# A mixture-of-experts decoder layer in float32: the 16 smallest experts in half-height blocks, five weight pieces unsplit, and a SwiGLU with fewer instructions

## The chip, the core and the metric

The kernel runs on one core of one Trainium2 chip, as one program. The metric is the device time of one launch in microseconds. All times below come from runs on the chip or from the hardware profile of one execution.

## The reference, cut to what matters

One layer of a hybrid decoder on 512 tokens of width 1024 in float32: a dense part (input projection, differential attention, a convolution branch, an output projection), then a mixture of experts, then a gated per-layer embedding and a norm. The change lies in the mixture of experts:

```python
logits = (xt @ w_router + b_router)               # 512 tokens, 32 experts
top_val, top_idx = lax.top_k(logits, TOP_K)       # TOP_K = 4
gates = jax.nn.softmax(top_val, axis=-1)
...
def expert_block(args):                           # rows: the tokens of one expert
    e, rows = args
    xb = xt[rows]
    gu = xb @ w_gu[e] + b_gu[e]                   # 1024 x 2048
    gate = jnp.minimum(gu[:, ::2], SWIGLU_LIMIT)  # 7.0
    lin = jnp.clip(gu[:, 1::2], -SWIGLU_LIMIT, SWIGLU_LIMIT)
    glu = gate * jax.nn.sigmoid(gate * SWIGLU_ALPHA)
    return ((lin + 1.0) * glu) @ w_down[e] + b_down[e]   # 1024 x 1024
```

Each output row is weighted by its token's gate and added to the token's row. Every expert has 3072 rows of 1024 weights, 12.58 MB; all 32 are read once, 403 MB. With the given inputs the router sends to the 32 experts, in rising order, 10, 13, 16, 19, 19, 23, 25, 26, 29, 30, 37, 43, 43, 52, 53, 57, 64, 67, 69, 71, 72, 80, 86, 86, 90, 92, 97, 101, 105, 140, 156 and 177 tokens. So in blocks of 128 tokens there are 35 blocks, since three experts need two.

## The kernel before

**Numbers in two parts.** A matmul on operands of the type fp32r is fast but rounds them. So each operand is split: a high part, the value rounded to fp32r, and a low part, the rest. A product is then three matmuls: high by high, low by high, high by low. The weights of an expert come as 24 pieces of 128 rows by 1024 columns; for each piece ScalarE writes the high part (`hi`, L866) and VectorE the low part (`lo`, L1243). For pieces 0 to 7 and 8 to 15 (the two halves of the gate-and-up matrix) and 16 to 23 (the down matrix) TensorE then runs 2 x 3 matmuls of 512 columns each, with the tokens as the stationary operand: 6 in a piece, 144 in a block, and 4 more for the bias (`gate_up`, `down`; every matmul is recorded on L1316).

**One block.** A block is 128 tokens of one expert. GpSimd gathers the rows of x by an indirect DMA (L617) two blocks ahead; TensorE transposes them (`turn_x`, L1559), ScalarE and VectorE split them (L852, L1232). After each half of gate-and-up, VectorE and ScalarE do the SwiGLU (`swiglu`, L1255 to L1265, and the sigmoid L870), TensorE transposes the result (`turn_h`, L1584), and it is split too (L874, L1249). ScalarE copies the block's output with its gates (`results_out`, L844) early in the next block, and GpSimd adds it to the rows of `sum_rows` in HBM by an indirect DMA (`scatter_before`, L599).

**Order and buffers.** Each engine has its instructions in a fixed order, written by hand, and they meet at semaphores. The high and low parts of six pieces fit (`w_hi`, `w_lo`, NB = 6): ScalarE may write piece p once TensorE has used piece p - 6 (`piece_used`). The raw weights lie in a ring of six slots of 4 pieces, 2 MB each, together exactly one expert. SyncE loads slot c of the next expert as soon as VectorE has made the low parts of that slot in the last block of the present expert (`lo_ready`, L503, L504). TensorE, VectorE and GpSimd loop over all blocks (35); ScalarE has one loop over experts and one over their blocks.

**Before the loop.** The routing is computed on VectorE in one chain of small instructions (L1138 to L1211), each waiting for the one before: counts, the first block of each expert, the place of each token, one-hot matrices; TensorE turns these into tables (`from_tab`, `to_tab`, `gate_tab`). Then come 8 additions of the down bias (`base`, L1216), the store of `sum_rows` (L566) and the first x.

## Time and profile before

| what | value |
|---|---|
| median of 3 runs | 1858.21 us (1853.12 to 1859.21) |
| profiled execution | 1854.08 us, of it span 1852.3 us |
| mean granted TensorE clock | 0.972 of full speed |
| TensorE, VectorE, ScalarE, GpSimd busy | 1714.6, 1538.5, 1190.5, 224.3 us |
| HBM read, written | 464.54 MB, 26.21 MB |

A busy TensorE is not one at its peak, since its matmuls overlap in the records. More is told by what each engine waited for, by the rhythm of the blocks, and by how many bytes moved in a stretch. The record of one instruction is longer than the distance to the next of its kind where they are pipelined; the distance is what counts for an engine's throughput.

### The profile page before, as it was taken

The page shows a single profiled execution, that of the slowest core. Times are in us where ns is not written, and L with a number is a line of the kernel's source. Part 1 is how long each engine was busy: PE and PEld are TensorE (multiplying, and loading weights), DVE is VectorE, ACT ScalarE, POOL GpSimd, SP SyncE. Part 2 cuts the span into 40 slices and gives each one's busy share as a digit, 9 for nine tenths or more (in the row PEclk, how much of TensorE's full clock was granted, in tenths as well). Part 3 has the DMA queues.
Part 4 walks back from the last instruction along what each step waited for, and adds up shares of the span by engine and source line. Part 5 has one row for each costly group of instructions (what it writes and reads, how often), then busy time and mean ns, then how long its engine had stood idle before and what let it go on. Part 6 is the DMA issues. An engine that isn't in the chain of part 4 may idle for free.

```text
span 1852.3 us, 24476 instructions
## 1 busy us (share of the span) xinstructions
PE 1714.6 (93%) x7602; PEld 1358.8 (73%) x7602; DVE 1538.5 (83%) x1759; ACT 1190.5 (64%) x1440; POOL 224.3 (12%) x242
## 2 busy tenths in 40 slices
PE   6999779995999999999999999999999999999967
PEld 5877557553777777777777777777777777777746
DVE  3598574326999999999999999999999999999843
ACT  4322564121777787777777877777777777777652
POOL 0000000001211111121111111211111111111100
PEclk9999888995999999999999999999999999999989
DMA  8112111733999999949999395799999999999621
GB/s 304 46 46 91 46 46 69 256 122 126 331 361 380 366 364 364 377 138 326 363 378 370 104 352 202 273 365 369 374 367 362 367 378 366 363 368 374 248 57 46
DMA packets 133569, 491.13 MB, mean 265 GB/s; under 512 B 6692, under 2 KB 7332, under 8 KB 133478
## 3 DMA queue, kind: packets, MB, share of 16 engines
q1 hardware_dynamic: 121110, 445.02, 63.4%
q0 software_dynamic: 11856, 43.52, 9.0%
q10 hardware_dynamic: 576, 2.23, 0.4%
q8 instruction: 16, 0.26, 0.1%
q14 instruction: 11, 0.09, 0.0%
HBM read 464.54 MB, written 26.21 MB: 265 GB/s over the span
## 4 chain that ended last, share of the span: by engine, by line
PE 58%; DVE 23%; issue 13%; ACT 4%; DMA 1%; DVEq 0%; POOL 0%; SPq 0%; POOLq 0%; ACTq 0%
PE ps L1316 55%; DVE UTr L1243 8%; DVE X L1260 3%; DVE X L1255 2%; DVE R1r L1243 2%; DVE X L1256 2%; ACT R2r L866 2%; PE ps L1559 2%; DVE X L1265 1%; DVE Xr L1249 1%; PE ps L1584 1%; DMA X<-in_x 0%; DMA sum_rows<-X 0%; DVE mx L1049 0%; ACT ringr L896 0%
## 5 line engine op out<-in xcount | busy, mean ns | idle before, releaser
L1243 DVE TENSOR_TENSOR UTr<-ring,R2r 128x1024 fp32r<-128x1024 f32 x560 | 653.7, 1219 | 47.2 <-ACT R2r L866 38.1
L1316 PE MATMUL ps<-R2r,R4r 128*128 128x512 f32 x1960 | 638.9, 396 | 6.2 <-DVE UTr L1243 6.2
L866 ACT ACTIVATE R2r<-ring 128x1024 fp32r<-128x1024 f32 x560 | 573.3, 1056 | 89.9 <-PE ps L1316 88.1
L1316 PE MATMUL ps<-UTr,R4r 128*128 128x512 f32 x1120 | 437.9, 391 | 0.0
L1316 PEld LDWEIGHTS ps<-R2r,R4r 128*128 128x128 f32 x1960 | 366.1, 188 | 91.5 <-DVE Xr L1249 11.2
L1316 PE MATMUL ps<-R1r,R4r 128*128 128x512 f32 x1400 | 386.4, 390 | 0.0
L1243 DVE TENSOR_TENSOR R1r<-ring,R1r 128x1024 fp32r<-128x1024 f32 x280 | 333.0, 1220 | 7.3
L866 ACT ACTIVATE R1r<-ring 128x1024 fp32r<-128x1024 f32 x280 | 287.6, 1051 | 31.0 <-PE ps L1316 31.0
L1316 PEld LDWEIGHTS ps<-R1r,R4r 128*128 128x128 f32 x1400 | 262.8, 188 | 55.4
L1316 PEld LDWEIGHTS ps<-UTr,R4r 128*128 128x128 f32 x1120 | 210.6, 188 | 45.4
L609 POOL CAST sel_c<-sel_tab 128x128 fp32r x35 | 86.0, 2457 | 654.1 <-PE ps L1316 654.1
L870 ACT ACTIVATE X<-X 128x512 f32<-128x512 f32 x70 | 44.2, 632 | 153.7 <-DVE X L1255 153.7
L1316 PE MATMUL ps<-UTr,ringr 128*128 128x512 f32 x512 | 126.7, 400 | 5.3 <-DVE ringr L974 4.3
L1316 PEld LDWEIGHTS ps<-UTr,ringr 128*128 128x128 f32 x512 | 97.0, 192 | 30.9 <-issue 9.7
L974 DVE TENSOR_TENSOR ringr<-ring,ringr 128x1024 fp32r<-128x1024 f32 (+1 forms) x52 | 54.1, 1055 | 71.7 <-ACT ringr L676 71.7
L1316 PE MATMUL ps<-R2r,Xr 128*128 128x512 f32 x280 | 109.4, 391 | 0.0
L1316 PE MATMUL ps<-R1r,Xr 128*128 128x512 f32 x280 | 109.3, 390 | 0.0
L1316 PE MATMUL ps<-ringr 128*128 128x512 f32 x352 | 91.8, 390 | 0.0
L599 POOL DMA_INDIRECT sum_rows<-R,to_c x36 | 57.8, 1605 | 248.6 <-ACT R L844 248.6
L1584 PE MATMUL ps<-ident,X 128*128 128x128 f32 x280 | 43.1, 276 | 41.5 <-DVE X L1265 41.5
L993 DVE SCALAR_TENSOR_TENSOR R<-R,cvec 128x512 f32<-128x512 f32 x120 | 80.9, 741 | 0.0
L1316 PEld LDWEIGHTS ps<-ringr 128*128 128x128 f32 x352 | 65.9, 188 | 14.2 <-issue 0.5
(232 smaller groups left out, 1591.0 us busy)
## 6 DMA issues: line engine op xcount, KB each, us to landing
ring<-in_w_gate_up SPq DMA_DIRECT2D x128, 2048.0 KB, 12.5
ring<-in_w_down SPq DMA_DIRECT2D x64, 2048.0 KB, 10.2
ring<-in_w_in SPq DMA_DIRECT2D x9, 2048.0 KB, 8.6
ring<-in_w_o SPq DMA_DIRECT2D x2, 2048.0 KB, 8.0
ring<-in_w_ple_gate SPq DMA_DIRECT2D x2, 2048.0 KB, 11.6
X<-in_x SPq DMA_DIRECT2D x4, 512.0 KB, 6.9
ring<-in_w_attn_out SPq DMA_DIRECT2D x1, 2048.0 KB, 7.8
ring<-in_w_conv_out SPq DMA_DIRECT2D x1, 2048.0 KB, 7.7
```

The lines of the kernel that those rows point to most:

```text
L599: nc.gpsimd.indirect_dma_start(out=sum_rows[:, :], out_offset=bass.IndirectOffsetOnAxis(ap=to_c[:, 0:1], axis=0), in_=y_sb, in_offset=None ...
L609: nc.gpsimd.tensor_copy(sel_c[:, :], sel_tab[:, bass.ds(b + 1, 1)].to_broadcast([P, P]))\
L866: nc.scalar.activation(w_hi[p % NB], raw_piece(p), ACT.Copy).then_inc(hi_ready, 1)
L870: nc.scalar.activation(sig_b, gate_b, ACT.Sigmoid, scale=ALPHA).then_inc(sig_ready, 1)
L974: last = nc.vector.tensor_tensor(flat(d_lo[n % 2][:, to], k), w, flat(d_hi[n % 2][:, to], k).bitcast(F32), ALU.subtract)
L993: nc.vector.scalar_tensor_tensor(conv[:, t, :], z[:, t, j:j + S], cvec[:, t, j:j + 1], conv[:, t, :], ALU.mult, ALU.add).then_inc(conv_tap, 1)
L1243: nc.vector.tensor_tensor(w_lo[p % NB], raw_piece(p), w_hi[p % NB].bitcast(F32), ALU.subtract).then_inc(lo_ready, 1)
L1255: nc.vector.tensor_scalar(gate_b, g2[:, 0, :], LIMIT, None, ALU.min).then_inc(gate_ready, 1)
L1256: nc.vector.tensor_scalar(lin_b, g2[:, 1, :], LIMIT, -LIMIT, ALU.min, ALU.max)\
L1260: nc.vector.scalar_tensor_tensor(lin_b, lin_b, 1.0, gate_b, ALU.add, ALU.mult)\
L1316: return nc.tensor.matmul(o, a, b, start=start, stop=stop, **kw)
L1584: last = nc.tensor.transpose(ps[:, 4 + ch, k * BT:(k + 1) * BT], h_tok[:, k * P:(k + 1) * P], ident[:, :])
```

## The change

**Two kinds of block.** The experts are ranked by their token counts on the chip (expert 0 is always first). The 16 with the fewest work in blocks of 64 tokens, the other 16 in blocks of 128 as before, and the order of work is small, large, small, large, both in rising size. With these inputs that gives 16 small blocks and 19 large ones; the three experts of two blocks are the 28th, 30th and 32nd in the order. SyncE, ScalarE, VectorE and TensorE loop over the 16 pairs and read the block numbers of each pair from a table (`packi`).

**In a small block** the gathered rows 64 to 127 repeat the 64 tokens, and the stationary operand holds the high parts of the 64 tokens beside their low parts. One matmul with a high weight part and one with a low part replace three; both halves of the result are summed afterwards. For gate-and-up ScalarE copies the upper half to SBUF (`fold_out`) and VectorE adds the lower one (`swiglu_of_sum`); for the down matrix the two halves are scattered one after the other onto the same rows. The scatter is in two DMAs of 64 rows in large blocks too.

**Unsplit pieces.** In small blocks the pieces 3, 7, 13, 17 and 19 (`RAW`) are not split: TensorE multiplies the raw float32 weights, one full float32 matmul of 512 columns for each half of the piece.

**SwiGLU.** The bias of the linear part is raised by 1 ahead of the loop, so the clip goes from 1 - 7 to 1 + 7. The sigmoid is taken of the unclipped gate and limited by the sigmoid's value at the clip. That leaves three VectorE instructions a half in place of four. In large blocks VectorE waits for the sigmoid before it starts on the half.

**Before the loop** the routing has more instructions, and the tables of the order come behind the tables of the tokens.

```diff
+    HB = BT // 2
+    NA = E // 2
+    MAXB = 60
+    RAW = (3, 7, 13, 17, 19)
...
+        x_both = R4r[:, 2048:4096].rearrange("p (k n) -> p k n", k=KD)
+        x_hi, x_lo = x_both[:, :, 0:BT], x_both[:, :, BT:2 * BT]
+        fold_c = R4[0:HB, 4096:5120]
+        h_both = Xr[:, 2048:4096].rearrange("p (k n) -> p k n", k=FT)
+        h_hi, h_lo = h_both[:, :, 0:BT], h_both[:, :, BT:2 * BT]
...
+            def expert_after_small(e):
+
+                first = sp.value_load(starti[0:1, bass.ds(e, 1)], min_val=1, max_val=MAXB - 1)
+                expert = sp.value_load(eidi[0:1, bass.ds(e, 1)], min_val=0, max_val=E - 1)
+                for c in range(SLOTS):
+
+                    sp.wait_ge(piece_used, first * NPB + (c + 1) * PC)
+                    sp.dma_start(chunk_slot(c), expert_chunk(expert, c)).then_inc(ring_in[c], 16)
...
+            with sp.Fori(0, E - 2, 2) as e:
+                expert_after_small(e + 1)
+                expert_after_large(e + 2)
...
+                pool.wait_ge(to_ready, b * 2 + 2)
...
+                                             in_=y_sb[0:HB, :], in_offset=None, compute_op=ALU.add)\
+                    .then_inc(scattered_half, 16)
+                pool.wait_ge(scattered_half, (b + 1) * 16)
+                nc.gpsimd.sem_inc(passed["pool"], 1)
+                nc.gpsimd.indirect_dma_start(out=sum_rows[:, :],
+                                             out_offset=bass.IndirectOffsetOnAxis(ap=to_c[:, 1:2], axis=0),
...
+            def hi(b, e, raw, *pieces_of):
+                for p in pieces_of:
+                    c = p // PC
+                    if p % PC == 0:
+                        act.wait_ge(ring_in[c], (e + (uses[c] + 1)) * 16)
+                    act.wait_ge(piece_used, b * NPB + (p + 1 + NPB - NB))
+                    nc.scalar.activation(w_hi[p % NB], raw_piece(p), ACT.Copy)\
+                        .then_inc(hi_ready, 2 if p + 1 in raw else 1)
...
+            def fold_out(b, ch):
+                act.wait_ge(gu_done, b * GUH + (ch + 1))
+                if ch == 1:
+                    act.wait_ge(lg_ready, b * GUH + 1)
+                nc.scalar.activation(fold_c, ps[HB:BT, 2 * ch:2 * ch + 2, :].rearrange("p a n -> p (a n)"),
+                                     ACT.Copy).then_inc(fold_ready, 1)
...
+            def small_block(b, e):
+                hi(b, e, RAW, 0, 1, 2, 4, 5)
+                results_out(b)
+                hi(b, e, RAW, 6, 8, 9, 10, 11, 12)
+                fold_out(b, 0)
+                hi(b, e, RAW, 14)
+                sig_of_sum(b, 0)
+                hi(b, e, RAW, 15, 16)
+                h_out(b, 0, HB)
+                hi(b, e, RAW, 18, 20)
+                fold_out(b, 1)
+                hi(b, e, RAW, 21)
+                sig_of_sum(b, 1)
+                hi(b, e, RAW, 22)
+                h_out(b, 1, HB)
+                hi(b, e, RAW, 23)
+                x_hi_out(b + 1)
...
+            link(nc.vector.scalar_tensor_tensor(key, cnt, float(E), iota[:, 0:E], ALU.mult, ALU.add))
+            link(nc.vector.memset(key[:, 0:1], -1.0))
+            for a in range(2 * TB - 1):
+                nc.vector.tensor_scalar(big[:, a, :], cnt, float(HB * (a + 1)), None, ALU.is_gt)\
...
-                def swiglu(ch):
-                    dve.wait_ge(gu_done, b * GUH + (ch + 1))
-                    g2 = ps[:, 2 * ch:2 * ch + 2, :].rearrange("p a n -> p (a n)").rearrange("p (n g) -> p g n", g=2)
-                    nc.vector.tensor_scalar(gate_b, g2[:, 0, :], LIMIT, None, ALU.min).then_inc(gate_ready, 1)
-                    nc.vector.tensor_scalar(lin_b, g2[:, 1, :], LIMIT, -LIMIT, ALU.min, ALU.max)\
-                        .then_inc(gu_read, 1)
-                    dve.wait_ge(gate_ready, b * GUH + (ch + 1))
-                    dve.wait_ge(gu_read, b * GUH + (ch + 1 + GUH))
-                    nc.vector.scalar_tensor_tensor(lin_b, lin_b, 1.0, gate_b, ALU.add, ALU.mult)\
-                        .then_inc(lg_ready, 1)
-                    dve.wait_ge(lg_ready, b * GUH + (ch + 1))
-                    dve.wait_ge(sig_ready, b * GUH + (ch + 1))
-                    dve.wait_ge(h_turned, b * GUH + (ch + 2))
-                    nc.vector.tensor_tensor(h_tok, lin_b, sig_b, ALU.mult).then_inc(h_ready, 1)
-
...
+            link(nc.vector.tensor_scalar(small, rank, float(NA), None, ALU.is_lt))
+            link(nc.vector.tensor_scalar(pos, rank, float(NA), float(E - 1), ALU.is_ge, ALU.mult))
+            link(nc.vector.scalar_tensor_tensor(pos, rank, 2.0, pos, ALU.mult, ALU.subtract))
...
+            link(nc.vector.tensor_tensor(ahead, pos.unsqueeze(1).to_broadcast([P, E + 1, E]),
+                                         iota[:, 0:E + 1].unsqueeze(2).to_broadcast([P, E + 1, E]), ALU.is_lt))
+            link(nc.vector.tensor_tensor(ahead, ahead, nblk[:, :].unsqueeze(1).to_broadcast([P, E + 1, E]), ALU.mult))
+            link(nc.vector.tensor_reduce(startp, ahead, AX_X, ALU.add))
+            link(nc.vector.tensor_copy(starti[:, :], startp))
+            link(nc.vector.scalar_tensor_tensor(packf, startp[:, 1:E:2], 128.0, startp[:, 0:E:2], ALU.mult, ALU.add))
+            link(nc.vector.scalar_tensor_tensor(packf, startp[:, 2:E + 1:2], 16384.0, packf, ALU.mult, ALU.add))
+            link(nc.vector.tensor_copy(packi[:, :], packf))
+            link(nc.vector.tensor_tensor(pairs, pos.unsqueeze(1).to_broadcast([P, E, E]),
+                                         iota[:, 0:E].unsqueeze(2).to_broadcast([P, E, E]), ALU.is_equal))
+            link(nc.vector.tensor_tensor(pairs, pairs, iota[:, 0:E].unsqueeze(1).to_broadcast([P, E, E]), ALU.mult))
+            link(nc.vector.tensor_reduce(eidf, pairs, AX_X, ALU.add))
...
+            def lin_clip(b, ch, n, g2):
+                nc.vector.tensor_scalar(lin_b[0:n, :], g2.rearrange("p (n g) -> p g n", g=2)[:, 1, :],
+                                        LIMIT + 1.0, 1.0 - LIMIT, ALU.min, ALU.max)                    .then_inc(lin_ready, 1 if n == HB else 2)
+                dve.wait_ge(lin_ready, b * 2 * GUH + (2 * ch + 2))
+
+            def glu(b, ch, n, g2):
+                nc.vector.scalar_tensor_tensor(lin_b[0:n, :], g2.rearrange("p (n g) -> p g n", g=2)[:, 0, :], LIMIT,
+                                               lin_b[0:n, :], ALU.min, ALU.mult).then_inc(lg_ready, 1)
+                dve.wait_ge(lg_ready, b * GUH + (ch + 1))
+                dve.wait_ge(sig_ready, b * GUH + (ch + 1))
+                dve.wait_ge(h_turned, b * GUH + (ch + 2))
+                nc.vector.scalar_tensor_tensor(h_tok[0:n, :], sig_b[0:n, :], SIG_MAX, lin_b[0:n, :],
+                                               ALU.min, ALU.mult).then_inc(h_ready, 1)
+
+            def swiglu_of_sum(b, ch):
+                dve.wait_ge(fold_ready, b * GUH + (ch + 1))
+                nc.vector.tensor_tensor(fold_c, fold_c, ps[0:HB, 2 * ch:2 * ch + 2, :].rearrange("p a n -> p (a n)"),
+                                        ALU.add).then_inc(lin_ready, 1)
+                dve.wait_ge(lin_ready, b * 2 * GUH + (2 * ch + 1))
+                lin_clip(b, ch, HB, fold_c)
+                glu(b, ch, HB, fold_c)
+
+            def swiglu_of_psum(b, ch):
+                dve.wait_ge(sig_ready, b * GUH + (ch + 1))
+                g2 = ps[:, 2 * ch:2 * ch + 2, :].rearrange("p a n -> p (a n)")
+                lin_clip(b, ch, BT, g2)
+                glu(b, ch, BT, g2)
...
+            def small_block(b):
+                lo(b, RAW, 0, 1, 2, 4, 5, 6, 8, 9, 10, 11, 12)
+                swiglu_of_sum(b, 0)
+                lo(b, RAW, 14, 15)
+                h_lo_out(b, 0, HB)
+                lo(b, RAW, 16, 18, 20)
+                swiglu_of_sum(b, 1)
+                lo(b, RAW, 21, 22)
+                h_lo_out(b, 1, HB)
+                lo(b, RAW, 23)
...
+            def both(o, s, p, js, first, end):
+
+                if p in RAW:
+                    return mm(o, s.bitcast(F32), raw_piece(p)[:, js], first, end)
+                mm(o, s, w_hi[p % NB][:, js], first, False)
+                return mm(o, s, w_lo[p % NB][:, js], False, end)
...
+                gate_up_small(b, 0, range(KD))
+                gate_up_small(b, 1, range(5))
+                turn_h(b, 0, HB)
+                gate_up_small(b, 1, range(5, KD))
+                down_small(b, range(4))
+                turn_h(b, 1, HB)
+                turn_next(b)
+                down_small(b, range(4, FT))
...
+                v = pe.value_load(packi[0:1, bass.ds(i, 1)], min_val=1, max_val=(1 << 21) - 1)
+                with pe.Fori(v & 127, (v >> 7) & 127) as b:
+                    small_block(b)
+                with pe.Fori((v >> 7) & 127, v >> 14) as b:
+                    large_block(b)
```

**Order of VectorE's instructions around the second SwiGLU**, before (`R2r`, `R1r` are high parts, `UTr`, `R1r` low parts, `X` the SwiGLU's tiles):

```order
L1243 TENSOR_TENSOR UTr<-ring,R2r 128x1024
L1255 TENSOR_SCALAR X<-ps 128x512
L1256 TENSOR_SCALAR X<-ps 128x512
L1259 REGISTER_ALU
L1260 SCALAR_TENSOR_TENSOR X<-X 128x512
L1265 TENSOR_TENSOR X<-X 128x512
L1242 REGISTER_ALU
L1243 TENSOR_TENSOR R1r<-ring,R1r 128x1024
```

The same place in a small block after the change:

```order
L1394 TENSOR_TENSOR UTr<-ring,R2r 128x1024
L1420 TENSOR_TENSOR R<-R,ps 64x1024
L1422 REGISTER_ALU
L1405 TENSOR_SCALAR X<-R 64x512
L1407 REGISTER_ALU
L1410 SCALAR_TENSOR_TENSOR X<-R,X 64x512
L1414 REGISTER_ALU
L1415 SCALAR_TENSOR_TENSOR X<-X 64x512
L1393 REGISTER_ALU
L1394 TENSOR_TENSOR UTr<-ring,R2r 128x1024
```

The four instructions of 512 columns have become an addition of 1024 columns and three of 512, all on 64 partitions.

**Order of TensorE's matmuls at the turn of the second half** (`turn_h`, then `turn_x`), before:

```order
L1316 MATMUL ps<-R2r,R4r 128x512
L1316 MATMUL ps<-R2r,Xr 128x512
L1316 MATMUL ps<-UTr,R4r 128x512
L1584 MATMUL ps<-ident,X 128x128 x4
L1632 ISA
L1559 MATMUL ps<-ident,R 128x128 x8
L1612 REGISTER_ALU
L1316 MATMUL ps<-R2r,R4r 128x512
L1316 MATMUL ps<-R2r,Xr 128x512
L1316 MATMUL ps<-UTr,R4r 128x512
```

In a small block after the change:

```order
L1501 MATMUL ps<-ring,Xr 128x512 x2
L1803 REGISTER_ALU
L1501 MATMUL ps<-R2r,Xr 128x512
L1501 MATMUL ps<-UTr,Xr 128x512
L1501 MATMUL ps<-R2r,Xr 128x512
L1501 MATMUL ps<-UTr,Xr 128x512
L1803 REGISTER_ALU
L1501 MATMUL ps<-ring,Xr 128x512 x2
L1766 MATMUL ps<-ident,X 128x64 x4
L1771 ISA
L1744 MATMUL ps<-ident,R 128x128 x8
```

A split piece has four matmuls in place of six, an unsplit one two on the raw ring, and the turn stands one piece later: four pieces are left behind it, not five.

**Order on GpSimd in a block**, before:

```order
L592 COPY gate_c<-gate_tab 128x1
L593 REGISTER_ALU
L593 COPY to_c<-to_tab 128x1
L597 ISA
L599 DMA sum_rows<-R,to_c 640x1024
L609 ISA
L609 COPY sel_c<-sel_tab 128x128
```

and after the change:

```order
L641 COPY gate_c<-gate_tab 128x1
L642 REGISTER_ALU
L642 COPY to_c<-to_tab 64x1
L643 REGISTER_ALU
L643 COPY to_c<-to_upper 64x1
L646 ISA
L649 DMA sum_rows<-R,to_c 640x1024
L655 DMA sum_rows<-R,to_c 640x1024
L665 ISA
L665 COPY sel_c<-sel_tab 128x128
```

The second scatter waits for the landing of the first, and the copy of the selection stands behind both.

## Rows read from the trace of the kernel before

**Rows 1.** The page: its span and busy times.

```profile
span 1852.3 us, 24476 instructions
PE 1714.6 (93%) x7602; PEld 1358.8 (73%) x7602; DVE 1538.5 (83%) x1759; ACT 1190.5 (64%) x1440; POOL 224.3 (12%) x242
```

**Rows 2.** Busy time by stretch: us, busy (count) by engine, clock, DMA share, GB/s.

```profile
651.70:688.66 36.96, 35.83 (x166) 29.27 (x165) 35.27 (x36) 28.53 (x32) 5.80 (x6) 1.00 1.00 370
1000.00:1036.96 36.96, 35.83 (x165) 29.28 (x165) 35.27 (x36) 28.54 (x33) 5.82 (x6) 1.00 0.71 254
```

**Rows 3.** Waits, 640 to 760 us: total, times, longest.

```profile
PE ps L1584 <- DVE X L1265: 4.5, 4, 1.1
SPq L504 <- DVE UTr L1243: 64.4, 12, 7.1
ACT R2r L866 <- PE ps L1316: 8.7, 22, 0.8
```

**Rows 4.** Timeline: start, length, instructions; and one line's instructions (x_hi, one a block).

```profile
1736.96 2.89 PE L1316 MATMUL ps<-R1r,R4r 128*128 128x512 f32 x12
384.78 4.03 PE L1316 MATMUL ps<-ring,R 128*128 128x512 f32 x9
L852 ACT ACTIVATE R4r<-ps x36: 1024/1028/1030, 456.3 to 1753.0; 128x1024 fp32r<-128x1024 f32 x36
```

**Rows 5.** Timeline, the second SwiGLU of one block.

```profile
1004.67 4.62 DVE L1243 TENSOR_TENSOR UTr<-ring,R2r 128x1024 fp32r<-128x1024 f32 x4
1009.21 0.68 DVE L1255 TENSOR_SCALAR X<-ps 128x512 f32<-128x512 f32 x1
1009.81 0.68 DVE L1256 TENSOR_SCALAR X<-ps 128x512 f32<-128x512 f32 x1
1010.52 0.69 DVE L1260 SCALAR_TENSOR_TENSOR X<-X 128x512 f32<-128x512 f32 x1
1011.24 0.69 DVE L1265 TENSOR_TENSOR X<-X 128x512 f32<-128x512 f32 x1
1011.85 2.35 DVE L1243 TENSOR_TENSOR R1r<-ring,R1r 128x1024 fp32r<-128x1024 f32 x2
```

**Rows 6.** Four stretches of one period; and the landings of the expert loads.

```profile
664.00:682.00 18.00, 16.87 (x83) 13.73 (x81) 17.77 (x21) 13.21 (x15) 2.88 (x2) 1.00 1.02 412
652.50:655.50 3.00, 3.00 (x15) 2.47 (x14) 2.64 (x4) 3.00 (x5) 1.55 (x1) 1.00 0.88 311
682.00:684.50 2.50, 2.50 (x12) 1.96 (x11) 1.87 (x3) 1.75 (x2) 1.32 (x3) 1.00 0.86 267
DMA to landing us min/median/max: 7.7/10.9/13.7
```

**Rows 7.** Routing, 421 to 452 us; the last row is a group of the whole run.

```profile
422.99 0.26 DVE L1147 TENSOR_REDUCE nblk<-R 128x32 f32<-128x96 f32 x1
427.78 2.29 DVE L1171 TENSOR_TENSOR UT<-iota,slf 128x2048 f32<-128x2048 f32 x1
433.15 6.68 PE L1316 MATMUL ps<-R,UT 128*128 128x144 f32 x32 [11.54 <-DVE R L1182]
441.63 0.19 DVE L1211 CAST to_tab<-R 128x48 int32<-128x48 f32 x1
449.22 0.69 DVE L1216 TENSOR_TENSOR X<-X,ps 128x512 f32<-128x512 f32 x1 [1.02 <-PE ps L1316]
450.92 0.69 DVE L1216 TENSOR_TENSOR X<-X,ps 128x512 f32<-128x512 f32 x1 [1.02 <-PE ps L1316]
L1049 DVE TENSOR_REDUCE mx<-ps 128x2 f32<-128x1024 f32 x4 | 4.9, 1224 | 0.1
```

**Rows 8.** The last scatter and what reads its rows.

```profile
1762.16 1.62 POOL L599 DMA_INDIRECT sum_rows<-R,to_c  x1 [6.36 <-ACT R L844]
1768.70 1.77 SPq L515 DMA_DIRECT2D X<-sum_rows  x4
1779.02 1.05 ACT L918 ACTIVATE R<-X 128x1024 f32<-128x1024 f32 x1
```

More of the change, by code:

```diff
@@ L1 @@
+import math
 from contextlib import ExitStack
@@ new lines, in _, with turn_h, turn_next @@
+            pe.wait_ge(in_order, 1)
+            def turn_h(b, ch, n):
+                pe.wait_ge(h_ready, b * GUH + (ch + 1))
+                pe.wait_ge(h_split, b * GUH + (ch + 1))
+                nc.tensor.sem_inc(passed["pe"], 1)
+                for k in range(4):
+                    last = nc.tensor.transpose(ps[:, 4 + ch, k * BT:k * BT + n],
+                                               h_tok[0:n, k * P:(k + 1) * P], ident[0:n, 0:n])
+                last.then_inc(h_turned, 1)
+            def turn_next(b):
```

397 lines of the change are left out of this document (239 added, 158 removed).

## The prediction, written before the changed kernel ran

> **What bounds the kernel now.** I read the page first: TensorE and VectorE are both busy for most of the span [rows 1]. Busy time doesn't tell which of them sets the pace, so I took one period of the expert loop by stretches. A block in the middle of a run of one-block experts takes 36.96 us, with TensorE busy 35.83 and VectorE 35.27, and with transfers at 370 GB/s and a share of 1.00. A block of an expert with two blocks, where transfers stop for part of it, also takes 36.96 us [rows 2]. So the loop does not wait for weights. The waits agree: SyncE waits for free slots, ScalarE for TensorE, and TensorE for nothing but the second SwiGLU, 1.1 us a block [rows 3]. The loop is TensorE's. 12 of its split matmuls take 2.89 us, a pitch of (2.89 - 0.39)/11 = 0.227 us; 148 of them are 33.6 us, and transposes and waits the other 3.4. A full float32 matmul is two records at a pitch of 0.43 (4.03 us for nine), 0.86 us together. From the first x_hi to the last, 35 blocks later, 1296.7 us pass [rows 4].
>
> The third resource is the transfers. Each block of a one-block expert moves 12.58 MB of weights and 1.05 MB of gathered and scattered rows. When only weights move it goes at 412 GB/s at a share of 1.02; around the two indirect DMAs lie dips of 3.0 us at 311 and 2.5 us at 267 GB/s, with shares of 0.88 and 0.86 [rows 6]. Transfers are nearly full today, and that is what decides this change.
>
> **Small blocks on the engines.** TensorE: 19 split pieces x 4 + 4 bias matmuls = 80 x 0.227 = 18.2; 5 unsplit pieces x 2 x 0.86 = 8.6; transposes and waits as before 3.4; sum 30.2 us against 36.96. VectorE: from 35.27 go 5 low parts at a pitch of (4.62 - 1.22)/3 = 1.13, so 5.7. The SwiGLU took 2.64 us a half from its first instruction to the next low part; with an addition of 1024 columns (1.2) and three of 512 (2.0) it is 3.3 [rows 5]. With the halved split of h the sum is 35.3 - 5.7 + 1.3 - 0.5 = 30.4 us. ScalarE, 28.5 now [rows 2], loses five casts of 1024 columns and gets two copies of that width, 1.03 each as x_hi [rows 4]: about 25.5, not a bound. The new chain (bias, fold_out, addition, sigmoid beside clip, two products, turn) is about 1.0 + 1.2 + 0.7 + 0.7 + 0.7 + handovers = 4.8 us, and TensorE has five split pieces, 4.5 us, to cover the first one. What is queued behind a VectorE that waits there are the low parts of 14 and 15, and TensorE waits for those. I take 1 us of new wait: a small block left to itself 31 us.
>
> **Large blocks.** VectorE saves one instruction, 0.6 us a half; the sigmoid that it now waits for needs only gu_done and runs while VectorE is still at its low parts. TensorE's wait of 1.1 falls to 0.5: 36.3 us. But a large block behind a small one starts with VectorE only one piece ahead. Fourteen low parts and a SwiGLU, 15.9 + 2.0 = 17.9, then end after TensorE's 12 pieces, 12 x 1.36 + 0.45 = 16.8, and the second half has the like: about 38.5 us. A pair left to itself takes 69.5 to 70 against 73.9.
>
> **The transfers cap this.** Each pair still moves two experts. What can one expert's transfers take at least, where nothing holds them up? Upper end: 36.96, if the dips are part of the indirect DMAs. Lower end: the dips fill up to 412 GB/s, 3.0 x (1 - 311/412) + 2.5 x (1 - 267/412) = 1.6 us, so 35.35. By the shares only 3.0 x 0.14 + 2.5 x 0.16 = 0.8 us are idle: 36.15. That is the nearest reading, and the second scatter DMA of each block adds part of a dip; I take d = 36.4.
>
> In the order of work the first 27 blocks are one-block experts. Loads start when the first slot is free (4.4 us for four pieces, and 2 until data flow), and block 26 (from 0) ends some 6 us after its last chunk has landed: 6.4 + 26 x 36.4 + 6 = 958.8 us. By the engines alone it would be 13 x 70 + 31 = 941, so transfers bind. Before: 27 x 36.96 = 997.9. Gain 39.1. This is more than 26 x 0.56, because the ring begins with one expert in hand, and today that lead is never used. The last eight blocks hold three two-block experts, where transfers rest and catch up: 37.5 + 36.3 + 2 x (31 + 38.5 + 36.3) = 285.4 against 295.7. Gain 10.3. **Loop: -49 us.**
>
> **Ahead of the loop** all is one chain on VectorE, hidden by nothing. Before the tables: five operations of 1024 columns at 1.22 (the reduce row) and their links, 6.3; four more comparisons 0.5; ten operations of 32 columns 2.3, less five that go, 1.1; ten on 16 columns in the slot chain 2.1; wider one-hots 0.8; the table's matmuls at 180 columns for 144, a quarter of 6.68, 1.5: +12.4. Behind the tables, three of 1056, three of 1024, five small and the raised bias: 9.6 before the eight additions of the down bias may start. These were paced by TensorE (1.71 us apart in the second half, for TensorE waits for the bank) and ended 451.6 - 441.8 = 9.8 us after the tables. Now four wait ready and four still come at 1.7: they end 17.9 after. +8.1 [rows 7]. SyncE, GpSimd, ScalarE and TensorE wait for the order tables too, which come before these additions and are covered by them. The extra memset on GpSimd is 0.3. **Start: +21 us.**
>
> **At the end** the last scatter was issued at 1762.16, landed by 1768.7, and its rows were read at 1779.0, when ScalarE was free. A second scatter costs about 6.5 us, of which the 5 of slack beyond the load's landing hide most: **+1.5 us** [rows 8]. Within the loop the second scatter is hidden: even if each takes twice the end's 6.5 us, both are over 26 us after their block's results were copied, and the next copy is due a block later, after 31.
>
> Sum: -49 + 21 + 1.5 = -27 us. Against the profiled execution's own 1854.1 that is 1827; the median of the runs is 4.1 above it, so the forecast is **1831 us**. The chip can tell 0.3%, 5.6 us, from no change.
>
> **A rule that speaks against the change.** The period moves 370 GB/s on average and its weight-only stretch 412 [rows 2, 6]. The Trainium skill, in "DMA: Bandwidth & Descriptors", section "Where 436 GB/s comes from", says that for transfers between HBM and SBUF the HBM side binds, at about 358 GB/s for a core. Estimated by that page, an expert's 13.63 MB would need 38.1 us, and the change would gain nothing in the first 27 blocks. The trace disagrees with it here, where one core runs alone: its block takes 36.96 with the same bytes.
>
> **Rivals.**
> - *Transfers are already full* (chance 0.14). For it: shares of 1.00 over the period, and both dips lie where an indirect DMA is issued, so the second scatter would add another, 0.4 us or more. Then d = 37.3, block 26 ends at 982, the loop gains 26: 1831 + 23 = 1854, about no change. Against: landings stay at 13.7 us at most, so today's loads never fall behind.
> - *Transfers have more room and small blocks flow* (0.14): d = 35.4, and pairs at 69. Block 26 then ends at 933, 26 us earlier: 1805. For it: 412 GB/s in long stretches.
> - *The handshakes of the small block set the pace* (0.14), and it gets slower. If VectorE can't cover the two landings of fold_out (each 1.3 with handover) and the sigmoid, a small block takes 34.5, and the large one behind it, without any lead, 39.5: 74 a pair, as today. The loop gains nothing and the start's 21 stays: 1881. It decides from 72.7 a pair on, where the gain of 16 pairs just pays for the start. For it: VectorE has 30.4 us of work in a block of 31. Against: its waits today are short.
> - *TensorE's clock falls* (0.02). In the loop every row shows a granted clock of 1.00, the 2.4 GHz level [rows 2]. Capped by transfers, TensorE would stand for some 1.2 us at each chunk. Four small blocks at 1.2 GHz, 27 us more each, would cost 80 net: about 1911. The Trainium skill, "TensorE: Matmul & The Clock Gate", section "HAM oscillation", warns of DMA waits between bursts of matmuls; the rows of this loop hold no such wait, so none can bear it out. A slower TensorE would soon have no waits left.
>
> **Numbers.** Forecast case 0.56 (its own range 1818 to 1846), the rivals 0.14, 0.14, 0.14 and 0.02. The range reaches from the second rival to past the first and part of the way to the third: 1804 to 1866. Faster by over 0.3%: 0.56 + 0.14 + a third of the first rival = 0.75; within 0.3%: 0.08; slower: 0.17.
>
> **What would show it.** The interval from the first to the last x_hi should be 1248 us (1296.7 now), the first x_hi at 477. In the first pairs TensorE should run without waits for weights; from about the sixth pair ScalarE's casts at the head of a chunk should wait for the ring DMA, with 375 to 385 GB/s throughout, and landings should grow from 12 to 25 us or more. The last eight blocks should show no waits for the ring. A small block at 31 us, a large one behind it at 38.5. I am wrong in the cap if no cast ever waits for a landing; in the handshakes if TensorE's waits for h_tok and h_split exceed 2 us in a small block; in the start if the tables come later than 454.5.

## The result, and the profile after

The changed kernel takes **1773.22 us** (median of 4 runs, 1771.18 to 1775.45) against 1855.89 (1853.12 to 1859.21): a ratio of 0.9554, 95% interval 0.9538 to 0.9570. The gain is 83 us where 27 were forecast, and the time lies below the forecast range.

The page of the changed kernel: span, busy times, the transfer rate in 40 slices of 44 us, and the chain that ended last.

```profile
span 1769.9 us, 23373 instructions
PE 1619.3 (91%) x6834; PEld 1214.2 (69%) x6835; DVE 1439.6 (81%) x1680; ACT 1128.9 (64%) x1392; POOL 327.6 (19%) x315
GB/s 308 58 28 77 87 48 72 121 156 178 78 363 396 401 396 397 401 396 397 401 397 395 402 401 396 397 401 401 391 402 401 394 219 355 166 342 212 161 55 48
PE 55%; DVE 22%; issue 9%; DMA 8%; ACT 5%; POOL 1%; DVEq 0%; ACTq 0%; SPq 0%; POOLq 0%
```

TensorE's and VectorE's busy times fell by 95 and 99 us [rows 1]. The rate is the surprise: 391 to 402 GB/s in every slice from the 13th to the 32nd, where a block had 370 before [rows 2]. Where the time went is read from the blocks' first splits of x (one an interval, L908; before L852 [rows 4]), in one line's instructions:

```profile
L908 ACT ACTIVATE R4r<-ps x36: 1014/1026/1030, 475.8 to 1668.7; 128x1024 fp32r<-128x1024 f32 x36
```

and from three stretches (columns as in [rows 2]): a pair of blocks, a longer interval, and a block of an expert with two.

```profile
713.50:780.00 66.50, 64.94 (x281) 49.19 (x280) 63.23 (x64) 53.02 (x60) 16.34 (x16) 1.00 1.03 398
1186.44:1224.58 38.14, 33.34 (x151) 26.87 (x152) 34.35 (x35) 28.09 (x33) 17.40 (x8) 1.00 1.03 399
1427.10:1463.18 36.08, 35.86 (x165) 29.27 (x164) 34.17 (x34) 29.25 (x32) 8.80 (x8) 1.00 0.82 292
```

The loop, first split to last, went from 1296.7 to 1192.9 us: -103.8 in the place of -49. It starts 19.5 us later (forecast 21), and the tail behind it is 1.9 longer (forecast 1.5). Most pairs take 32.5 + 34.2 = 66.7 us, a large block behind a large one 36.1. Four intervals stand out, though: 37.2, 38.1, 38.1 and 36.7 us, and in front of some of them one of 33 to 33.8; together they are 16.6 us longer than the others. TensorE's idle time in the 38.1 is 4.8 us, 1.2 in its like. In 500 to 1450 us ScalarE waits for weights twelve times (us in total, times, longest); the kernel before has no such wait there:

```profile
ACT R2r L920 <- DMA ring<-in_w_down: 12.5, 8, 3.1
ACT R1r L920 <- DMA ring<-in_w_down: 2.0, 2, 1.0
ACT R2r L920 <- DMA ring<-in_w_gate_up: 1.0, 2, 0.5
```

The loads that wait for a large block (L541) land so long after their issue, in us; it was 13.7 at most before [rows 6]:

```profile
DMA to landing us min/median/max: 7.9/22.4/26.4
```

So the cap that was forecast is there, but an expert takes less time under it than forecast. Three questions follow. What is the cap, and why was it read wrongly? Which part of the change brings how much? And what are the four long intervals?

### The profile page after: what moved, and what is told of

Its sections match the earlier page's. It is cut to its first block, busy times and chain, and to the rows that moved or that the text cites. A ratio compares the mean times of both kernels' runs of the same rounds, so it can differ in the third digit from the quotient of the medians.

```text
span 1769.9 us, 23373 instructions
## 1 busy us (share of the span) xinstructions
PE 1619.3 (91%) x6834; PEld 1214.2 (69%) x6835; DVE 1439.6 (81%) x1680; ACT 1128.9 (64%) x1392; POOL 327.6 (19%) x315
## 4 chain that ended last, share of the span: by engine, by line
PE 55%; DVE 22%; issue 9%; DMA 8%; ACT 5%; POOL 1%; DVEq 0%; ACTq 0%; SPq 0%; POOLq 0%
PE ps L1501 52%; DVE UTr L1394 8%; DMA ring<-in_w_down 7%; DVE R1r L1394 3%; DVE X L1410 2%; ACT R2r L920 2%; DVE X L1405 2%; PE ps L1744 1%; PE ps L1766 1%; DVE R L1420 1%; DVE Xr L1400 1%; DVE X L1415 1%; ACT X L924 0%; DMA X<-in_x 0%; DVE mx L1145 0%
## 5 line engine op out<-in xcount | busy, mean ns | idle before, releaser
L1394 DVE TENSOR_TENSOR UTr<-ring,R2r 128x1024 fp32r<-128x1024 f32 x496 | 579.9, 1216 | 44.4 <-ACT R2r L920 43.5
L1501 PE MATMUL ps<-R2r,R4r 128*128 128x512 f32 x1200 | 405.1, 399 | 9.4 <-DVE UTr L1394 9.4
L1501 PE MATMUL ps<-UTr,R4r 128*128 128x512 f32 x744 | 292.0, 392 | 0.0
L1501 PEld LDWEIGHTS ps<-R2r,R4r 128*128 128x128 f32 x1200 | 223.6, 189 | 63.5 <-issue 12.7
L1501 PE MATMUL ps<-R1r,R4r 128*128 128x512 f32 x712 | 179.8, 399 | 0.0
L1501 PEld LDWEIGHTS ps<-R1r,R4r 128*128 128x128 f32 x712 | 133.7, 188 | 34.8 <-issue 7.7
L1501 PEld LDWEIGHTS ps<-R1r,Xr 128*128 128x128 f32 x648 | 122.6, 189 | 27.1
L665 POOL CAST sel_c<-sel_tab 128x128 fp32r x35 | 63.5, 1813 | 266.9 <-PE ps L1501 266.9
L655 POOL DMA_INDIRECT sum_rows<-R,to_c x36 | 71.7, 1991 | 221.9 <-DMA sum_rows<-R,to_c 221.9
L1501 PE MATMUL ps<-UTr,Xr 128*128 128x512 f32 x248 | 98.1, 396 | 0.0
L1501 PEld LDWEIGHTS ps<-R2r,Xr 128*128 128x128 f32 x400 | 72.7, 189 | 33.1 <-DVE Xr L1400 16.9
L649 POOL DMA_INDIRECT sum_rows<-R,to_c x36 | 59.3, 1648 | 193.4 <-ACT R L900 193.4
L1501 PE MATMUL ps<-ring,R4r 128*128 128x512 f32 x192 | 91.8, 600 | 0.0
```

Source lines behind the costliest of these rows:

```text
L649: nc.gpsimd.indirect_dma_start(out=sum_rows[:, :], out_offset=bass.IndirectOffsetOnAxis(ap=to_c[:, 0:1], axis=0), in_=y_sb[0:HB, :], in_of ...
L655: nc.gpsimd.indirect_dma_start(out=sum_rows[:, :], out_offset=bass.IndirectOffsetOnAxis(ap=to_c[:, 1:2], axis=0), in_=y_sb[HB:BT, :], in_o ...
L665: nc.gpsimd.tensor_copy(sel_c[:, 0:BT], sel_tab[:, bass.ds(b + 1, 1)].to_broadcast([P, P]))\
L1394: nc.vector.tensor_tensor(w_lo[p % NB], raw_piece(p), w_hi[p % NB].bitcast(F32), ALU.subtract).then_inc(lo_ready, 2 if p + 1 in raw else 1)
L1501: return nc.tensor.matmul(o, a, b, start=start, stop=stop, **kw)
```

## Experiments on the transfers: 370 GB/s was what was asked for

**One scatter in the place of two** (in the changed kernel). The weights came faster beside a scatter than before, and the scatter was the only thing that was new there.

```python
-  in_=y_sb[0:HB, :] ... .then_inc(scattered_half, 16)
-  in_=y_sb[HB:BT, :] ... .then_inc(scattered, 16)
+  in_=y_sb, ... .then_inc(scattered, 16)      # upper rows go to a second copy of the sum
```

> The changed kernel with one 128-row scatter per block in the place of the two of 64 rows; so that no row is named twice in one transfer, rows 64 to 127 are added to a second copy of the sum that nobody reads (that part of the result is left out). What it tells apart is why the weights arrive at 398 GB/s behind the change and at 370 before it. Theory A (a deeper backlog of weight transfers): nothing moves; 395 to 400 GB/s in the blocks where the queue is full, 34.2 us per expert, 1773 us within 4, waits of ScalarE for the ring's down weights 10 to 15 us in sum. Theory B (the split of the scatter): the rate falls back to about 370 GB/s, an expert takes 13.63 MB / 370 = 36.8 us, a pair of single-block experts 73.7 us in the place of 68.0 with its stalls, so about 13 x 5.7 = 74 us more: 1840 to 1850 us, with some 90 us of waits for the ring.

1775.85 us (1775.19 to 1776.96), ratio 0.9559 [0.9543, 0.9574]. A pair in its trace:

```profile
711.84:778.60 66.76, 64.95 (x280) 49.24 (x280) 62.13 (x62) 52.55 (x60) 10.50 (x12) 1.00 1.03 396
```

396 GB/s, not 370: theory B falls. In this kernel, too, some intervals are 38.0 us long; the last experiments deal with those. The mirror of this edit, **two scatters in the kernel before**:

> The kernel before with its scatter in two transfers of 64 rows, one behind the other. Both theories expect the time of before, 1856 us within 4, since VectorE sets its pace at 36.97 us a block. Theory A (backlog): the rate while a scatter is in flight stays near the 318 GB/s of before or, where weights are not in flight, anything below. Theory B (split): 375 to 390 GB/s while a half scatter is in flight beside weight transfers, as in the changed kernel, and the mean while the ring loads rises from 370 to about 398. A third reading, that the scatter's second half costs a wait of its own on the chain to the y buffer, would show 1 to 3 us a block: 1890 to 1960 us.

1855.97 us (1852.85 to 1859.46), ratio 0.9992 [0.9982, 1.0002]; one block:

```profile
680.67:717.65 36.98, 35.84 (x165) 29.28 (x164) 35.29 (x36) 28.55 (x31) 7.18 (x8) 1.00 1.00 370
```

370 GB/s with the scatter split, 396 without: whether there is one scatter or two is not what makes the rate.

**The changed kernel without low parts** asks for weights faster than they can come:

```python
-  nc.vector.tensor_tensor(w_lo[p % NB], raw_piece(p), w_hi[p % NB], ALU.subtract).then_inc(lo_ready, ...)
+  nc.vector.sem_inc(lo_ready, ...)
-  mm(o, s, w_lo[p % NB][:, js], False, end)     # and the two like it in large blocks
```

> The changed kernel with the low parts of the weights left out of the blocks (VectorE's subtractions and the matmuls that use them are gone from all experts, so that part of the result is missing; ScalarE's copies, the SwiGLU, the gathers and scatters stay). The engines then need far less than the weights take, and the queue of weight transfers is never empty: this measures the cap itself. Theory (398 GB/s beside one gather and one scatter per expert): 13.63 MB every 34.2 us, about 1688 us with 398 in all slices of the loop. If the cap were the 370 of the kernel before: 36.8 us an expert, 1770 us. If there is more room than 398: 412 GB/s (the stretches between two scatters) would be 33.1 us an expert, 1653 us.

1732.06 us (1731.27 to 1733.51). A pair:

```profile
706.91:775.37 68.46, 52.53 (x195) 35.57 (x194) 14.84 (x20) 52.26 (x60) 9.55 (x17) 0.88 1.03 398
```

VectorE is busy for 15 of 68 us, and the pair still takes 68.46 = 2 x 34.2, at 398 GB/s. That is the cap. My time of 1688 was 44 us off. I had let the second blocks of three experts run beside transfers, but a slot is only free in an expert's last block: the last eight blocks took 240.0 us, where five experts at 34.2 make 171. Against that the first 27 intervals took 913.8 us, 9.6 less than 27 x 34.2.

With the short-chain kernel of the next section there are now four kernels whose rate is known. They asked for 13.63 MB every 36.97 us (369 GB/s), every 35.87 (380), every 33.3 (409) and faster still, and got 370, 382, 398 and 398. **370 was the demand and never a limit.** The share of busy transfer engines said nothing of it: 1.00, 1.02, 1.03, 1.03. It reads full well before the rate is at its highest. The plainest case is in the kernel before, in the period of [rows 2], while its scatter is in flight; the second line is the same part of a block in the changed kernel with one scatter:

```profile
656.00:663.50 7.50, 7.50 (x35) 6.18 (x34) 7.03 (x7) 5.41 (x6) 0.00 (x0) 1.00 1.02 300
721.70:729.20 7.50, 7.50 (x35) 6.16 (x34) 7.50 (x8) 6.81 (x8) 0.95 (x1) 1.00 1.03 350
```

Both shares read full, at 300 GB/s and at 350. So a scatter does slow the weights, to 350 for 412 GB/s, but in the kernel before this stretch still had room to fill.

## Experiments on the parts of the change

**The short SwiGLU chain alone**, in the kernel before:

```python
-  tensor_scalar(gate_b, gate, LIMIT, min); tensor_scalar(lin_b, lin, LIMIT, -LIMIT, min, max)
-  scalar_tensor_tensor(lin_b, lin_b, 1.0, gate_b, add, mult); tensor_tensor(h_tok, lin_b, sig_b, mult)
+  tensor_scalar(lin_b, lin, LIMIT + 1.0, 1.0 - LIMIT, min, max)      # biases already raised by 1
+  scalar_tensor_tensor(lin_b, gate, LIMIT, lin_b, min, mult)
+  scalar_tensor_tensor(h_tok, sig_b, SIG_MAX, lin_b, min, mult)      # sigmoid read PSUM itself
```

> The kernel before with the shorter SwiGLU chain alone (linear biases raised by one ahead of the loop, sigmoid straight from PSUM, two clips folded into the multiplications: three VectorE operations a half in the place of four). Theory now (a large block behind any block takes 36.07 us, as in the changed kernel): 35 blocks x 0.90 us = 31 us less, and 0.7 us more ahead of the loop: 1825 us within 4. The forecast's step (0.6 us a block off VectorE): 1835 us. Rival (the weights cap a block at 13.63 MB / 370 GB/s = 36.8 us): 1850 us or more, with waits for the ring; if the rate goes up with the backlog there are none.

1816.14 us (1814.77 to 1820.28), ratio 0.9773 [0.9756, 0.9789]: 40 us less, more than the 31 expected.

```profile
676.35:712.22 35.87, 35.84 (x165) 29.30 (x164) 34.19 (x34) 29.02 (x32) 4.07 (x6) 1.00 1.02 382
```

TensorE is busy for 35.84 of 35.87 us. The whole wait of 1.1 us a block [rows 3] is gone, where the forecast took off 0.6: 35 x 1.1 = 38.5. VectorE's work fell by 1.1 us as well, and the sigmoid had ended before VectorE came to need it.

**All pieces split** (the changed kernel with none of the five unsplit):

```python
-  RAW = (3, 7, 13, 17, 19)
+  RAW = ()
```

> The changed kernel with no unsplit pieces: all 24 pieces of a small block are split in two. By the forecast's terms TensorE's work of a small block falls from 30.2 by 5 x (1.71 - 0.86) = 4.3 us to 25.9, VectorE's rises from 30.4 by 5 x 1.19 to about 36.4, so a small block takes about 36.4 us, a pair 72.5 us and no wait for the ring is left: 1773 + 16 x 5.8 - 17 = 1849 us, 1840 to 1860. Rival (64-token blocks give the gain by themselves and the weights set the pace of 34.2 an expert): a pair stays at 68 to 69 us and the time at 1773 to 1790 us.

1857.62 us (1851.82 to 1861.06), ratio 1.0005 [0.9993, 1.0018]. As measured, half-height blocks with all pieces split give back all that the chain brought. Two pairs of it:

```profile
842.37:916.13 73.76, 64.81 (x281) 51.33 (x280) 68.70 (x69) 57.78 (x64) 24.54 (x16) 0.95 0.96 363
1281.49:1351.87 70.38, 64.28 (x281) 51.57 (x280) 68.70 (x69) 57.89 (x64) 18.03 (x16) 0.95 1.00 377
```

The same 68.70 us of VectorE's work stand in both, and one pair takes 3.4 us longer. VectorE's work alone does not explain the longer one; something comes and goes. In the pairs that take 73.8 us the large block has 38.0, nearly the 38.5 that the forecast had for VectorE's debt, and near the 38.1 of the long intervals of the changed kernel.

## Experiments on the long intervals: a held gather

The timeline of the changed kernel at the start of its 38.1 us interval (start, length, instructions; a releaser in brackets):

```profile
1186.43 1.96 POOL L670 COPY from_c<-from_tab 128x1 int32 x1 [7.78 <-PE ps L1744]
1188.26 1.21 DVE L1383 TENSOR_TENSOR R4r<-ps,R4r 128x1024 fp32r<-128x1024 f32 x1
1189.21 7.95 POOL L673 DMA_INDIRECT R<-u_rows,from_c  x1 [0.83 <-POOL from_c L670]
1189.40 4.61 DVE L1394 TENSOR_TENSOR UTr<-ring,R2r 128x1024 fp32r<-128x1024 f32 x4
1193.94 2.34 DVE L1394 TENSOR_TENSOR R1r<-ring,R1r 128x1024 fp32r<-128x1024 f32 x2
1197.16 0.20 POOL L641 COPY gate_c<-gate_tab 128x1 f32 x1
1197.39 1.27 ACT L900 ACTIVATE R<-ps,gate_c 128x512 f32<-128x512 f32 x2 [4.24 <-POOL gate_c L641]
1198.55 3.89 ACT L920 ACTIVATE R2r<-ring 128x1024 fp32r<-128x1024 f32 x4
1199.63 3.50 DVE L1394 TENSOR_TENSOR UTr<-ring,R2r 128x1024 fp32r<-128x1024 f32 x3 [3.35 <-ACT R2r L920]
```

GpSimd's issue of the gather takes 7.95 us, where its like takes 1.0 or 1.24. It began just as VectorE began a run of six low parts without a pause, and it ended 0.9 us after that run. GpSimd copies the gate's column only behind it, ScalarE's results wait 4.24 us for that column, ScalarE's next copies stand behind those, and VectorE ran dry for 3.35 us. So GpSimd got through when VectorE had run dry, and VectorE ran dry only because GpSimd was held. The copy L670, 1.96 us for 0.18, ends with a low part too. Such an issue stands in three of the four long intervals (at 847, 984 and 1189 us), 13 times in the kernel with all pieces split, and nowhere in the kernel before, where VectorE paused by the end of each issue. In the kernel without low parts no issue of the loop takes over 1.00 us. The fourth long interval has the same chain one instruction later: the issue got through in 1.36 us, and the copy of the gate's column was held, 7.10 us for 0.20, to the end of such a run:

```profile
1324.76 1.36 POOL L673 DMA_INDIRECT R<-u_rows,from_c  x1 [0.83 <-POOL from_c L670]
1326.12 7.10 POOL L641 COPY gate_c<-gate_tab 128x1 f32 x1
```

A run of low parts over the issue is not enough, though. In the kernel with all pieces split three issues (at 589.4, 954.7 and 1320.0 us) took 1.00 us with the same run, in nearly the same place, over them. What decides which issue is caught stays open.

The Trainium skill, "SBUF — State Buffer", section "Who interferes with whom", says that a VectorE instruction with two SBUF inputs and a GpSimd instruction that reads SBUF exclude each other, and that the one that comes first has the port. The low parts read ring and w_hi, both in SBUF, and the trace agrees that they hold the issue, 7.95 us for 1.0. It differs in two things, and there the measurement decides: the section speaks of a lock for one instruction, and here the hold lasts over a run of six; and it infers that such a two-input instruction does not hold up the generation of descriptors, while here the issue of an indirect DMA is what is held.

**A pause for the gather**, in the kernel with all pieces split:

```python
   x_lo_out(b + 1)
+  dve.wait_ge(gather_issued, b + 1)      # GpSimd raises it behind the gather's issue
```

> The kernel with all pieces split, and one wait more: VectorE starts no low part of the next block before GpSimd has issued the gather. In the kernel without this wait the gather's issue takes 7.95 us in the place of 1.0 in 13 blocks, always where VectorE's low parts stand back to back over it, and it ends 0.9 us after VectorE has run out of work; GpSimd's gate column and with it ScalarE's results come 4.2 us late, and the block takes 38.0 us. Theory now (a GpSimd instruction is held while VectorE runs low parts, whose two inputs both lie in SBUF): a gap of about 1 us lets the issue through, no issue is over 2.5 us, a pair takes 70.3 us as in the two pairs where nothing was held (36.5 + 33.8) and the time falls by 13 x 3.4 = 45 us to about 1813. Rival, the forecast's reason (VectorE has more work than TensorE in a small block and hands its debt to the large one): the block stays at 38 us, and the time at 1857 or above.

1822.34 us (1820.82 to 1825.24), ratio 0.9815 [0.9799, 0.9832], 35 us less for one wait more. The issue and VectorE beside it:

```profile
802.25 1.00 POOL L674 DMA_INDIRECT R<-u_rows,from_c  x1 [0.83 <-POOL from_c L671]
801.30 1.21 DVE L1385 TENSOR_TENSOR R4r<-ps,R4r 128x1024 fp32r<-128x1024 f32 x1
802.69 4.63 DVE L1396 TENSOR_TENSOR UTr<-ring,R2r 128x1024 fp32r<-128x1024 f32 x4 [0.18 <-issue]
```

VectorE paused for 0.18 us, and that was enough: the issue got in ahead of the run and ended in 1.00 us while the run went on. All 35 gathers of the loop took 1.00 us.

**The columns ahead of the gather** takes away what waits for it, not the hold:

```python
   sel_ready ...
+  columns(b + 1)        # gate_c, to_c; was at the head of the next turn of the loop
   indirect_dma_start(out=xg, ...)
```

> The kernel with all pieces split, and GpSimd's gate and row columns of the next block copied ahead of the gather's issue and not behind it, so that ScalarE's results no longer stand behind that issue. Theory now: the issue is held as before or longer (to the next pause of VectorE), but nobody waits for it, and the blocks of 38.0 us fall to 34: 1813 us, 1808 to 1825. Rival (VectorE's debt, or the late gather itself): 1850 us or more.

1820.12 us (1815.1 to 1822.04), ratio 0.9796 [0.9777, 0.9815]. The issue is now held for up to 17 us:

```profile
800.79 17.02 POOL L674 DMA_INDIRECT R<-u_rows,from_c  x1 [0.83 <-POOL from_c L671]
814.60 2.35 DVE L1394 TENSOR_TENSOR UTr<-ring,R2r 128x1024 fp32r<-128x1024 f32 x2
816.87 0.68 DVE L1405 TENSOR_SCALAR X<-ps 128x512 f32<-128x512 f32 x1
817.58 0.69 DVE L1410 SCALAR_TENSOR_TENSOR X<-ps,X 128x512 f32<-128x512 f32 x1
```

It ended at 817.81 us, 0.9 after the last of 14 low parts, as at 1197.16 in the changed kernel; but here VectorE did not pause, it went on with instructions that read PSUM. So what ends the hold is the end of the low parts, and no pause is needed. The blocks of 38.0 are gone all the same, since nobody waits for the issue.

Both times are 7 to 9 us above the 1813 expected. The mean pair of the two traces takes 70.7 and 70.8 us and not 70.3, with a granted clock of 0.90 to 1.00 from block to block, and their loops start 3.8 and 1.8 us later than without the edits. Two different edits, one that removes the hold and one that removes only the wait for it, thus give the same 35 to 38 us: in this kernel those are the held gather, and not VectorE's debt. Half-height blocks without the hold, at 1820 to 1822 us, are still no faster than the short chain alone in the kernel before, 1816.14: it is the unsplit pieces that make them pay.

**The same edit in the changed kernel** asks whether its 16.6 us are the hold or the weights:

> The changed kernel with the columns copied ahead of the gather's issue. It has 5 intervals of 36.7 to 38.1 us, in 3 or more of which the gather's issue was held for 6.8 to 7.95 us. Theory W (the weights set the sum, the hold only decides where the lack of weights shows): two experts take 68.4 us of transfers and 66.5 us of work, the ring covers about 4.5 pairs, so 13 pairs lose 13 x 1.9 - 8.6 = 16 us with or without the hold: 1770 to 1774 us, the long intervals replaced by many of 33 to 34.5 and waits for the ring. Theory H (the holds alone make the loss): five long intervals go, 1753 to 1757 us.

1771.41 us (1771.24 to 1773.93), ratio 0.9541 [0.9528, 0.9554]: theory W. A late pair, and ScalarE's waits for weights (500 to 1450 us):

```profile
1256.91:1325.35 68.44, 65.13 (x280) 49.43 (x280) 63.45 (x64) 53.40 (x61) 32.06 (x17) 1.00 1.03 398
```

```profile
ACT R2r L920 <- DMA ring<-in_w_down: 25.3, 7, 3.8
```

From 1052 us to the end of the one-block experts every pair takes 68.44 us, the number of the kernel without low parts. All the waits for weights together rose from 15.5 to 25.5 us, and the time stayed. The issue is still held in this kernel, seven times for 17.02 us and once for 6.80, but only one interval of a one-block expert is longer than 34.9 us (36.7). In the changed kernel a wait for the held GpSimd costs 4 us, in which the ring fills up again for two or three pairs; where nobody waits for it, the same time is lost in small waits for weights.

## A version that is faster than both

If the weights are late only where many one-block experts follow one another, another order helps.

**Two-block experts spread** over pairs 4, 9 and 14:

```python
-  pos of a large expert = 2 * rank - 31
+  pos of a large expert = 2 * ((5 * rank + 3) & 15) + 1
```

> The changed kernel with another order of the experts: the 16 larger ones take the pairs in steps of five, so that the three that have two blocks stand in pairs 4, 9 and 14 (counted from 0) and not in the last three. Theory: in a stretch of single-block experts the engines ask for 13.63 MB every 33.3 us and get them every 34.2, about 1.8 us a pair too late; the ring holds about five pairs of that before a wait shows, and a second block (36 us in which no new expert is needed) fills it again. So the 16.6 us of longer intervals (33.8 + 37.2, 33.0 + 38.1, 33.8 + 38.1 and 36.7) go and some 1 us is added by more small operations ahead of the loop: 1757 us, 1754 to 1761. Rival 1 (the second blocks refill less than they must): half of the stalls stay, 1765. Rival 2 (the longer intervals are no lack of weights): 1773 to 1775.

1761.78 us (1757.58 to 1763.18), ratio 0.9481 [0.9466, 0.9495], just above the 1754 to 1761 expected. The loop lost 10.8 of the 16.6 us; two held gathers (7.95 us each) stay, with intervals of 38.02. The start rose by 2.2 us and not by 1.

**The order's tables earlier**: a comparison, its product and the raised biases in VectorE's 3.48 us wait for the table, the rest between the eight additions.

> The changed kernel with the tables of the order moved ahead of the loop: two of the comparisons and the raised linear biases are done while VectorE waits 3.48 us for the table of the blocks, and the rest lies between the eight additions of the biases of the down projection, which TensorE delivers one by one. VectorE then has 11.4 us of work behind the tables (453.2) in the place of 17.7, so the last addition ends at about 464.6 and not at 470.9, and the first split of x moves from 475.8 to 469.5: 6.3 us less, 1767 us, 1764 to 1769. Rival (something else holds the first block, such as the store of the sum or GpSimd's memset): 1772 to 1773.

1766.50 us (1764.82 to 1769.21), ratio 0.9513 [0.95, 0.9526]: 6.7 us less, as worked out. The trace bears this out only in part: it is of the slowest of the five runs, and the first split of x comes at 471.3 us in it, 4.5 earlier and not 6.3.

**Both, and two edits at the start**:

> The two edits before together, and two more at the start: GpSimd's 1.8 us memset of the bias parts is done ahead of its wait for the last addition, and VectorE waits for the stored sum ahead of its first SwiGLU (the first place that writes where the sum lay) and no longer ahead of its first low part. If the terms add up: 1757 - 6.3 - 2 = 1749 us, 1745 to 1753, with the first split of x at about 467.5. Rival (an earlier start only meets weights that have not arrived): 1755 to 1758.

1751.24 us (1746.65 to 1752.08), ratio 0.9423 [0.9408, 0.9437]. The sum holds within 2 us, not its parts: the first split of x came at 472.5, not 467.5, for the new position costs 2.2 us and the store of the sum took 9.7 us to land against 7; its first interval takes 37.6 us where that of the spread kernel takes 33.3. Against that no gather is held, which is worth 8.6 us (its two holds cost the spread kernel that much), and ScalarE's waits for weights fall to 1.8 us. That the total fits is in part luck.

**With the columns first as well**:

> The kernel with the earlier start and the spread experts, with the columns copied ahead of the gather's issue as well. It had no held gather and no long interval left in its trace, so the theory expects the same time, 1749 to 1752 us, and a shorter distance between its fastest and slowest run if a hold comes by chance in some runs (1746.7 to 1752.1 without the edit). Rival (the columns are now late on another path, since they stand behind the wait for both scatters): 1755 or above.

1750.07 us (1749.3 to 1752.21), ratio 0.9428 [0.9415, 0.9441], the same within its measurement. Its loop:

```profile
L909 ACT ACTIVATE R4r<-ps x36: 1015/1026/1031, 470.6 to 1648.2; 128x1024 fp32r<-128x1024 f32 x36
```

1177.6 us, 15.3 less than in the changed kernel. The last two versions gain another 22 and 23 us on it.

## Why the prediction was wrong, step by step

- *The kernel before is TensorE's, and waits only 1.1 us a block.* Right; the short chain alone made it 0.03 us.
- *The cap, d = 36.4 us an expert.* **This step failed.** It measured 34.2, below even the lower end of 35.35. The upper end was no bound: 36.96 was the pace at which the engines asked. The lower end was wrong in its working: it took the two dips out of the period of before and put the rest at nothing, because the share there was full. The rest holds the scatter's 7.5 us at 300 GB/s, share 1.02, and with a full queue the same stretch runs at 350: 7.5 x (1 - 300/350) = 1.1 us more, and 35.35 - 1.1 = 34.3 us. This estimate comes out at the measured 34.2. A safe lower end was in [rows 6] as well, 13.63 MB / 412 GB/s = 33.1 us. "Transfers are nearly full today" was read from a share of 1.00, and this is the sentence to distrust. By the forecast's own formula, 6.4 + 26 x 34.2 + 6 is 901.6 us in the place of 958.8: 57 us, as much as the whole miss.
- *The shape of the cap.* Right but for the rate: it binds in the run of one-block experts, the first wait for weights comes in the fifth pair (forecast: the sixth), landings grow to 26 us, the rate is 398 and not 375 to 385 GB/s, and the last eight blocks show no wait for the ring. But the first 27 intervals took 917.2 us, 15.6 above the formula. Some 4.5 of them are its lead: in the first interval 9.0 MB came, so loads ran 10.9 us behind and not 6.4. The other 11 I have not broken down; the kernel without low parts, bound by transfers, takes 913.8 us for the same intervals, so most of them lie in the two ends of the formula. One is seen: the first load is issued 12.7 us after the first split of x (at 488.5 us), where I had put 4.4.
- *Small block 31 us, large 36.3, large behind small 38.5, pair 69.5 to 70.* The small block is near (66.7 - 36.1 = 30.6); the others were too dear: 36.1, 36.1 and 66.7. TensorE's 30.2 was 29.3 (64.94, and 0.2 for the part of the pair outside the stretch, less 35.84), VectorE began the large block's low parts 1.5 us ahead of TensorE's first piece (1120.9 and 1122.3), and the chain's wait went entirely. In the last eight blocks, which no transfer binds, this is 275.7 against the forecast's 285.4: 10 us.
- *The reason for 38.5.* A block of 38 us exists, 13 times with all pieces split, but what makes it is the held gather: with VectorE's pause the large block takes 34.0 to 35.4, though VectorE's 68.8 us of work in a pair of 70.6 leave it hardly an idle moment.
- *Start +21, tail +1.5.* Near: +19.5 and +1.9; the tables came at 453.2, ahead of the 454.5.
- *Rivals.* "More room" (0.14) was the right one and still too dear at 1805, for it took d = 35.4 and pairs of 69. The handshakes did not show: TensorE's waits for h_tok are 1.2 us a pair. The clock stayed at 1.00 in nearly all intervals (0.91 in one).

The sum: 45 us from the first 27 intervals (57 less 15.6, and 3.1 by which those of before, 1001.0, were above the 997.9 that I had put), 10 from the last eight, 1 from start and tail, together the 55 us between 1827 and the profiled 1771.8.

## What to carry to other kernels

A transfer rate in a steady loop can be just what the loop asks for, and a busy share near 1.00 beside it does not tell the two apart (here it stood at 300, 350, 370 and 398 GB/s). The best stretch, in which only weights move, bounds the rate from above (412), and a kernel that leaves enough of the compute out measures it (398). Bound a resource from a stretch in which it is the one waited for, or say that there is none. What an engine copies for others should stand ahead of anything on its queue that can be held, and unequal pieces of work are worth spreading where a prefetch as deep as one piece has to carry them.

## What was not expected of the hardware

- The rate of 2 MB weight loads beside one gather and one or two scatters an expert is 396 to 398 GB/s when the queue is never empty, 412 where only weights move, and 350 while a scatter of 128 rows is in flight; the share of engine time reads 1.02 at 300, 1.00 at 370 and 1.03 at 398.
- The issue of a gather by GpSimd takes 1.0 us, and in some blocks 6.8 to 17.03 us when VectorE runs subtractions of two SBUF operands back to back over it; those of 7.95 and 17.02 us end 0.9 us after the last of them. With a gap of 0.18 us ahead of the run none of 35 was caught; without it 13 were, and three with the same run over them were not. Weight loads by SyncE went on at 409 to 411 GB/s through the three holds of the changed kernel.
- Splitting an accumulating scatter of 128 rows into two of 64, one waiting for the other, cost nothing in either kernel (1855.97 for 1856.63, 1773.22 for 1775.85).
